# Samples' indexer, key and value steps of a decode layer issued between the k-tiles of projection tiles

## The edit

The samples' indexer steps move between the k-tiles of the first QA tile by a list that all engines follow, together with nine instead of six prompt dots. Their turned pages use PSUM banks 0 and 1 of the second half, and these late dots alternate between two banks instead of four. The samples' score product moves into the second QA tile. Key pages are turned in pairs of samples within QA tiles 4 to 7 and copied back over the pages themselves, and all key dots stand in VA. Probabilities and values move into the first tile of the first head, which is written out ahead of the loop over the other heads. On VectorE the order of the eight top-k pieces changes, and the last piece comes after the samples' queries are packed.

```diff
-DOTS, LATE_DOTS = IH * (QB - 1), (IH - 2) * (QB - 1)
+DOTS, LATE_DOTS = IH * (QB - 1), (IH - 3) * (QB - 1)
...
+TURN, SCORE, DOT = range(3)
+SAMPLE_STEPS = ((0, TURN, 0), (1, TURN, 1), (1, DOT, 39), (2, DOT, 40), (3, DOT, 41), (4, DOT, 42),
+                (5, SCORE, 0), (5, TURN, 2), (6, SCORE, 1), (6, TURN, 3), (7, DOT, 43), (7, DOT, 44),
+                (8, SCORE, 2), (8, TURN, 4), (9, SCORE, 3), (9, TURN, 5), (10, DOT, 45), (10, DOT, 46),
+                (11, SCORE, 4), (11, TURN, 6), (12, SCORE, 5), (12, TURN, 7), (13, SCORE, 6), (13, DOT, 47),
+                (14, SCORE, 7))
...
-        kpages = at("kpages", M0, [P, NS * PAGES, P])
+        kpages = at("kpages", M0, [P, NS, 516])
...
-        kt_b = at("kt_b", R0, [P, 2, CW])
...
+        def dot_bank(j):
+            return j % 4 if j < LATE_DOTS else 2 + j % 2
...
+            def load_pages(first, last):
+                for j in range(first, last):
+                    page = sp.value_load(pt_i[0:1, j:j + 1])
+                    b, g = j // PAGES, j % PAGES
+                    sp.dma_start(kpages[:, b, g * P:(g + 1) * P], cache_k[one(page), :, :].rearrange("a p d -> (a p) d")
+                                 ).then_inc(s_pk if b < NS // 2 else s_pk2, 16)
+                    sp.dma_start(vpages[:, j:j + 1, :], cache_v[one(page), :, :].rearrange("a p d -> p a d")
+                                 ).then_inc(s_pv, 16)
+            for i in range(1, 4):
                 for u in range(4):
                     qa_unit(i, u)
-                    for v in range(3 if u < 2 else 2):
-                        load_page(10 * i + (0, 3, 6, 8)[u] + v - 10, (kpages, cache_k, s_pk), (vpages, cache_v, s_pv))
-            for j in range(30, NS * PAGES):
-                load_page(j, (kpages, cache_k, s_pk), (vpages, cache_v, s_pv))
+                    load_pages(*(32 * (4 * i + u - 4 + e) // 12 for e in range(2)))
...
-                    pe.wait_ge(s_rl, j - 3)
+                    pe.wait_ge(s_rl, j - 3 if j < LATE_DOTS else j - 1)
...
+            def turn_sample_pages(b):
+                if b == 0:
+                    pe.wait_ge(s_pi, 16 * NS * PAGES)
+                pe.wait_ge(s_rl, LATE_DOTS)
+                if b >= 2:
+                    pe.wait_ge(s_sk, b - 1)
+                for g in range(0, PAGES, 2):
+                    last = turn(B[:, b % 2, g // 2 * P:(g // 2 + 1) * P],
+                                ipages[:, PAGES * b + g:PAGES * b + g + 2, :].rearrange("p a d -> p (a d)"), P)
+                last.then_inc(s_st, 1)
...
+                pe.wait_ge(s_sk, b + 1)
+                for half in range(2):
+                    for n, q in enumerate((qis_hi, qis_lo)):
+                        last = mm(G[:, 2 + half, 0:258], q[:, P * b:P * b + P], kis[:, b % 2, half, :],
+                                  start=(b == 0 and n == 0), stop=(b == NS - 1 and n == 1))
+                last.then_inc(s_ss, 1)
+            def sample_steps(k):
+                for at_, what, n in SAMPLE_STEPS:
+                    if at_ == k:
+                        (turn_sample_pages, sample_dots, dot)[what](n)
...
-                if k == 9:
+                if k == 3:
                     pe.wait_ge(s_rl, DOTS)
-                    pe.wait_ge(s_sr, 1)
...
+            tile(TILE_QA, TILE_QA, unit_of(TILE_QA), unit_of(TILE_QA), ready=sample_steps)
+            pe.wait_ge(s_sr, 1)
+            tile(TILE_QA + 1, TILE_QA + 1, unit_of(TILE_QA + 1), unit_of(TILE_QA + 1), ready=sample_scores)
+            def turn_keys(b):
+                if b == 0:
+                    pe.wait_ge(s_scs, 1)
+                    pe.wait_ge(s_pk, 16 * NS * PAGES // 2)
+                if b == NS // 2:
+                    pe.wait_ge(s_pk2, PK20 + 16 * NS * PAGES // 2)
+                if b >= 2:
+                    pe.wait_ge(s_ak, b - 1)
+                for g in range(PAGES):
+                    last = turn(B[:, b % 2, g * P:(g + 1) * P], kpages[:, b, g * P:(g + 1) * P], P)
+                last.then_inc(s_at, 1)
+            def keys_between(t):
+                def ready(k):
+                    if k in (4, 12):
+                        turn_keys(2 * (t - 4) + k // 8)
+                return ready
+            for t in range(2, IH // 2):
+                m = TILE_QA + t
+                tile(m, m, unit_of(m), unit_of(m), ready=keys_between(t) if t >= 4 else None)
...
+            def sample_key_dots(k):
+                if k == 4:
+                    pe.wait_ge(s_qam, 1)
+                    pe.wait_ge(s_ak, NS)
+                if 4 <= k < 4 + NS:
+                    b = k - 4
                     for half in range(2):
                         last = mm(B[0:64, 2 + half, 0:257], qam[:, 64 * b:64 * b + 64],
-                                  kt_b[:, b % 2, 257 * half:257 * half + 257], start=(b == 0), stop=(b == NS - 1))
+                                  kpages[:, b, 257 * half:257 * half + 257], start=(b == 0), stop=(b == NS - 1))
                     last.then_inc(s_aq, 1)
-                if step == 2:
+                if k == 5:
...
+            tile(TILE_VA, TILE_VA, unit_of(TILE_VA), unit_of(TILE_VA), ready=sample_key_dots)
...
+            def sample_outputs(k):
+                if k == 2:
+                    turn_tokens(vt, P, TILE_VA, 2)
+                if k == 5:
+                    turn_sample_probs()
+                if k == 8:
                     pe.wait_ge(s_xd, TAKEN0)
                     pe.wait_ge(s_pv, 16 * NS * PAGES)
-                if k >= PV_FROM:
-                    sample_output(k - PV_FROM)
-            tile(TILE_VA, TILE_VA, unit_of(TILE_VA), unit_of(TILE_VA), between=turn_sample_probs,
-                 ready=sample_outputs_between)
-            sample_output(KT - PV_FROM)
-            turn_tokens(vt, P, TILE_VA, 2)
-            for b in range(KT - PV_FROM + 1, NS):
-                sample_output(b)
-            pe.wait_ge(s_yd, 6)
-            mm(B[:, 1, 0:64], vs[:, :], pown_s[:, :]).then_inc(s_so, 1)
-            with pe.Fori(0, NH) as i:
+                if k >= 8:
+                    b = k - 8
+                    for g in range(PAGES):
+                        mm(B[:, 0, NH * b:NH * b + NH], vpages[:, PAGES * b + g, :], pt_s[:, g, NH * b:NH * b + NH],
+                           start=(g == 0), stop=(g == PAGES - 1))
+            def sample_own_outputs():
+                pe.wait_ge(s_yd, 6)
+                mm(B[:, 1, 0:64], vs[:, :], pown_s[:, :]).then_inc(s_so, 1)
...
+            pe.wait_ge(s_nms, 1)
+            def head(i, first=False):
...
+                head_tile(0, ready=sample_outputs if first else None)
+                if first:
+                    sample_own_outputs()
...
+            head(0, first=True)
+            with pe.Fori(1, NH) as i:
+                head(i)
...
+            def sample_keys_high(b):
                 act.wait_ge(s_st, b + 1)
                 if b >= 2:
                     act.wait_ge(s_ss, b - 1)
                 for half in range(2):
+                    nc.scalar.copy(kis[0:ID, b % 2, half, 0:256], B[half * ID:half * ID + ID, b % 2, 0:256]
                                    ).then_inc(s_kisa, 1)
+            for at_, what, n in SAMPLE_STEPS:
+                if what == TURN:
+                    sample_keys_high(n)
+                elif what == DOT:
+                    dot_rectified(n)
+                    if n == 44:
+                        high(unit_of(TILE_QA) + 3)
             act.wait_ge(s_ss, NS)
             act_fn(relu_s[:, :, :], G[:, 2:4, 0:257], ACT.Relu).then_inc(s_sr, 1)
+            def turned_key(b):
                 act.wait_ge(s_at, b + 1)
+                nc.scalar.copy(kpages[:, b, 0:CL], B[:, b % 2, :])
+                nc.scalar.copy(kpages[:, b, CL:CL + 1], kt[:, NP_ + b:NP_ + b + 1]).then_inc(s_ak, 1)
+            for n in range(unit_of(TILE_QA) + 4, unit_of(TILE_HEAD) + 1):
+                high(n)
+                b = n - unit_of(TILE_QA + 5) - 1
+                if 0 <= b < NS:
+                    turned_key(b)
+            high(unit_of(TILE_HEAD) + 1)
+            high(unit_of(TILE_HEAD) + 2)
             act.wait_ge(s_nms, 1)
             act_fn(p_s[:, :], p_s[:, :], ACT.Exp, bias=st[0:64, 42:43], accum_out=st[0:64, 43:44]).then_inc(s_exps, 1)
+            high(unit_of(TILE_HEAD) + 3)
...
+            for at_, what, n in SAMPLE_STEPS:
+                if what == TURN:
+                    sample_keys_low(n)
+                elif what == DOT:
+                    dot_added(n)
...
+            def query_taken(t):
+                scaled(halves(qa[:, t, :]), TILE_QA + t, (TILE_QA + t) % 2)
+            short, long = (score[:, 0, 0:2 * P], score[:, 1, 0:3 * P]), (score[:, 2, :], score_s[:, :])
+            for t in range(7):
+                if t == 2:
+                    sample_scores_in()
+                take(*(long if 2 <= t < 6 else short))
+                query_taken(t)
+                if t == 5:
```

(143 more changed lines are left out.)

## What the kernel has to compute

```python
h = rmsnorm(x, norm1_g); proj = h @ w_in        # x: (512 + 8) tokens x 2048
qa, ka, va, qi, ki, wi, qr, kr, vr, gr = split(proj)
# 8 attention heads of 128 (one shared key and value head), 16 indexer heads of 64, 8 retention heads of 128
s = einsum('bqhd,bkd->bqhk', qi, ki)                       # indexer
score = einsum('bqhk,bqh->bqk', relu(s), wi) * 64 ** -0.5   # plus the causal mask
_, idx = top_k(score, 128)                                  # chosen keys of each query
p = softmax(qa . k[idx] * 128 ** -0.5); attn = p . v[idx]
# samples: k, v, ki = the gathered pages and the sample's own new row; L = 513
ret = retention(qr, kr, vr, state)
x = x + concat(attn, rmsnorm(ret) * silu(gr)) @ w_out
y = rmsnorm(x + relu(rmsnorm(x) @ w_up) ** 2 @ w_down)
```

## Baseline

| | before |
|---|---|
| median of three runs, us | 2290.96 |
| profiled execution, us | 2292.0 |
| its span, us | 2290.1 |
| TensorE matmul busy | 2244.0 (98%) |
| VectorE busy | 1526.1 (67%) |
| ScalarE busy | 1027.5 (45%) |
| GpSimd busy | 1040.7 (45%) |
| mean granted TensorE clock | 0.993 |

### One profiled run, no edit

One profiled execution on the slowest core, in us unless ns is written; L12 is line 12 of the kernel. 1 busy time (PEld: TensorE's weight loads), 2 busy tenths in 40 slices (PEclk: granted clock), 3 DMA queues, 4 the chain that ended last, 5 costly groups with the idle time before them and its releaser, 6 DMA issues.

```text
span 2290.1 us, 45560 instructions
## 1 busy us (share of the span) xinstructions
PE 2244.0 (98%) x18034; PEld 2198.6 (96%) x18034; DVE 1526.1 (67%) x2094; ACT 1027.5 (45%) x1310; POOL 1040.7 (45%) x793
## 2 busy tenths in 40 slices
PE   8989999999999999999999999999999999999997
PEld 7979899999999899989999999999999999999997
DVE  5779435565555744777777777777766676766687
ACT  5541222233232333556666666666544334444454
POOL 3524233333333554544445544445545445544553
PEclk9999999999999999999999999999999999999998
DMA  6525233333333345356677766677876666655632
GB/s 232 144 62 160 62 85 95 95 88 93 92 88 115 127 121 148 113 145 195 189 203 201 204 192 195 189 201 216 280 244 218 211 205 218 226 183 184 210 112 85
DMA packets 470756, 367.90 MB, mean 161 GB/s; under 512 B 18162, under 2 KB 436146, under 8 KB 470066
## 3 DMA queue, kind: packets, MB, share of 16 engines
q1 hardware_dynamic: 456082, 346.85, 51.3%
q10 hardware_dynamic: 14512, 18.79, 2.5%
HBM read 287.80 MB, written 77.80 MB: 160 GB/s over the span
## 4 chain that ended last, share of the span: by engine, by line
PE 34%; issue 30%; POOL 27%; DVE 4%; DMA 3%; ACT 1%; SPq 0%; POOLq 0%; DVEq 0%; ACTq 0%
PE psum L704 27%; POOL w_lo L665 26%; PE psum L740 6%; DMA w_raw<-in_w_in_dram 2%; PE psum L737 1%; DVE score L1809 0%; DMA raw<-in_w_down_dram 0%; POOL w_lo L636 0%; DMA xr<-x_transposed 0%; DVE a_lo L1948 0%; ACT w_hi L1225 0%; SPq L452 0%; DMA x_transposed<-xr 0%; ACT a_hi L1228 0%; ACT relu_p L1228 0%
## 5 line engine op out<-in xcount | busy, mean ns | idle before, releaser
L665 POOL TENSOR_TENSOR w_lo<-raw,w_hi 128x512 fp32r<-128x512 f32 x512 | 670.7, 1337 | 651.4 <-ACT w_hi L1459 645.6
L740 PE MATMUL psum<-bs,w_hi 128*128 128x260 f32 x3584 | 646.2, 283 | 2.8 <-DVE xr L2203 1.4
L636 POOL TENSOR_TENSOR w_lo<-w_raw,w_hi 128x512 fp32r<-128x512 f32 (+1 forms) x268 | 354.9, 1347 | 572.7 <-ACT w_hi L1225 572.4
L704 PE MATMUL psum<-a_hi,w_hi 128*128 128x260 f32 (+2 forms) x2016 | 584.9, 290 | 6.3 <-DVE a_lo L1716 3.2
L704 PE MATMUL psum<-a_hi,w_lo 128*128 128x260 f32 (+2 forms) x2016 | 577.2, 286 | 0.0
L704 PE MATMUL psum<-a_lo,w_hi 128*128 128x260 f32 (+2 forms) x2016 | 575.7, 286 | 0.0
L740 PEld LDWEIGHTS psum<-bs,w_hi 128*128 128x128 f32 x3584 | 552.2, 188 | 4.1 <-issue 3.4
L740 PE MATMUL psum<-bs,w_lo 128*128 128x260 f32 x1792 | 506.0, 282 | 0.0
L704 PEld LDWEIGHTS psum<-a_hi,w_hi 128*128 128x128 f32 (+1 forms) x2016 | 378.5, 188 | 12.1 <-DVE a_lo L1716 4.3
L704 PEld LDWEIGHTS psum<-a_lo,w_hi 128*128 128x128 f32 (+1 forms) x2016 | 378.2, 188 | 2.6 <-issue 1.9
L704 PEld LDWEIGHTS psum<-a_hi,w_lo 128*128 128x128 f32 (+1 forms) x2016 | 378.2, 188 | 0.0
(11 more groups left out here) (338 smaller groups left out, 3600.0 us busy)
## 6 DMA issues: line engine op xcount, KB each, us to landing
raw<-in_w_up_dram SPq DMA_DIRECT2D x128, 512.0 KB, 6.1
raw<-in_w_down_dram SPq DMA_DIRECT2D x128, 512.0 KB, 4.9
bs<-hidden_blocks SPq DMA_DIRECT2D x56, 1040.0 KB, 8.9
w_raw<-in_w_in_dram SPq DMA_DIRECT2D x100, 512.0 KB, 3.7
hidden_blocks<-hc_hi SPq DMA_DIRECT2D x32, 910.0 KB, 4.6
hidden_blocks<-hc_lo SPq DMA_DIRECT2D x32, 910.0 KB, 8.8
w_raw<-in_w_out_dram SPq DMA_DIRECT2D x32, 512.0 KB, 3.9
x_transposed<-xr ACTq DMA_DIRECT2D x2, 2080.0 KB, 7.2
```

The source lines that it names most:

```text
L636: last = nc.gpsimd.tensor_tensor(w_lo[:, slot, part, 0:cols], w_raw[:, raw, part, 0:cols], w_hi[:, slot, part, 0:cols].bitcast(F32), ALU.s ...
L665: last = nc.gpsimd.tensor_tensor(w_lo[:, ring(n), part, :], raw[:, b, part, :], w_hi[:, ring(n), part, :].bitcast(F32), ALU.subtract)
L704: last_mm = nc.tensor.matmul(out[:, half, :], w[:, slot, k, 0:cols], a[:, k0 + k, tokens], start=(first and k == 0 and part == 0), stop=(l ...
L740: return nc.tensor.matmul(out, lhsT, rhs, start=start, stop=stop, skip_group_check=True)
```

## Expected

TensorE was taken to bound the kernel where the change acts; about 5 us from the samples' indexer block plus 1.7 at the keys gave about 6.7 us off 2290.96, so 2284.3 us, between 2280 and 2289.

## Timing with the edit

The edit saved 0.63% of the run time.

The changed kernel takes 2275.95 us (median of four runs, 2275.85 to 2278.0) against 2291.07 us of the kernel before: 15.1 us less, a ratio of 0.9937 with a 95% interval of 0.9921 to 0.9952.

The account below looks back on a forecast made before the run.

Parts of the forecast that it names:

- TensorE bounds the stretch, and moved work costs the same: From 165 to 240 us TensorE is busy 75.00 of 75.00 us; key dots 8.4, turns 5.0, values 7.6 us cost the same anywhere.
- the reordered top-k on VectorE holds up no tile: In the key tiles VectorE has some 4 us of slack, so its reordered top-k should not hold up a tile.
- one stall stays, at dot 41, for the rectified dot 39: Dot 41 waits for ScalarE to rectify dot 39 after copying both first samples' pages; 2 us allowed.
- The further 0.5 us for smaller stalls: In the chain through ScalarE and VectorE, 0.5 us was allowed for stalls smaller than that at dot 41.
- the block returns about 5 us: Samples' indexer block, 15.28 us: 6.6 us idle plus about 0.9 for the clock, less 2 and 0.5 for stalls.
- 1.7 us at the keys: At the keys only the 1.7 us wait for the packed queries can be saved.
- the change can only return time in which TensorE stands still or runs slowed between tiles: Since TensorE bounds the kernel where the change acts, only such time returns; all moved work is still done.
- later stages pass the gain on: Later stages are TensorE's and pass on the gain of about 6.7 us.
- The rival that did not come: First QA tile: ScalarE and VectorE alternate over 17 items, hold-ups halve the clock, ending near 2296 us; chance of slower 0.07.

## Looking back

### Why the prediction was right in direction and wrong in size

**The main cause.** The gain of 13.2 to 15.1 us (two timings of the changed kernel) has three parts, which show when the change is undone step by step. With the samples' indexer steps put back into one block between tiles, and nothing else undone, the kernel was still 8.9 us faster than the kernel before; with the old list of prompt dots put back as well, 4.9 us. (A prompt dot is one of the indexer's 48 products of queries and keys, numbered from 0.) So issuing the indexer steps between k-tiles is worth 4.3 to 6.2 us, the new list of dots 4.0, and the rest (keys, values and top-k order) 4.9. The forecast had 5, nothing and 1.7 for them. In the first of two traces of each kernel, the stretch from the first page turn to the second QA tile fell from 30.03 to 22.61 us by the first part; and the second took away a wait that has nothing to do with the samples, so that the last QI tile (QI tiles make the indexer's queries) fell from 14.42 to 10.70 us. The kernel before, with only its last six dots issued later in that tile, became 3.5 us faster.

**Right: TensorE bounds the stretch, and moved work costs the same.** The matmul counts are equal, and the key dots, values and key turns cost 8.7, 7.6 and 4.8 us after 8.4, 7.6 and 5.0. As forecast, the reordered top-k on VectorE holds up no tile: from 140 to 300 us TensorE waits for nothing after the change.

**Right: one stall stays, at dot 41, for the rectified dot 39.** It was put at 2 us. TensorE's timeline after the change, with ScalarE's copies and rectified dots ahead of it:

```profile
134.26 0.51 PE L758 MATMUL psum<-k_parts,q_parts 128*128 128x384 f32 x2
137.57 0.74 PE L758 MATMUL psum<-k_parts,q_parts 128*128 128x512 f32 x2 [2.08 <-ACT relu_p L1268]
```

```profile
135.56 1.55 ACT L1370 CAST kis<-psum 64x256 fp32r<-64x256 f32 x4
137.13 0.77 ACT L1268 ACTIVATE relu_p<-psum 128x256 f32<-128x256 f32 x2
```

ScalarE copies both samples' pages until 137.11 and only then rectifies; TensorE had stood still since about 135.5. Counted from the start of the stretch as in the trace of before, that is 142.7 and 141.1, where the forecast had about 142.7 and 141. The further 0.5 us for smaller stalls did not come.

**A little low: the block returns about 5 us.** The changed kernel with the steps back in a block does the same work in this stretch, in 29.92 us; the changed kernel takes 22.61 and 24.07 us in its two traces. That is 7.3 and 5.9 us, and 4.3 to 6.2 by times. Idle time gives 4.8 and 4.9 of it (6.90 us of idle time in the block, 2.08 and 1.99 interleaved), where the forecast had 6.6 less 2.5; busy time gives 2.5 and 0.9 (23.02 us in the block, 20.53 and 22.08 interleaved), where it had 0.9 for the clock. The term was sound.

**Near by luck: 1.7 us at the keys.** From the fifth QA tile to the second tile of head 0 it is 93.41 to 92.10, so 1.3 us in the first traces. Against the second trace of the kernel before it is 2.8, because there the clock fell right behind the samples' own outputs. In four traces without the change's key and value part this stretch took 93.39, 93.41, 94.90 and 94.93 us, in four with it 92.10 to 92.12. So the clock fell there in two of four traces with the values right ahead of the first head's tile and in none of four with them spread over its k-tiles; the forecast has no term for this, and no run tells whether the spreading is what keeps the clock up.

**The step that failed: "the change can only return time in which TensorE stands still or runs slowed between tiles".** Such time was looked for between tiles only; the sum has no term for the QI tiles, although the change alters their list of dots. These are the lines, which the diff in front leaves out:

```diff
-SLOTS_OF_DOTS = (2, 3, 4, 5, 6, 7, 9, 10, 11, 12, 13, 14)
-DOTS_AT = {t: {k: 12 * (t - 4) + n for n, k in enumerate(SLOTS_OF_DOTS)} for t in (4, 5, 6)}
-DOTS_AT[7] = {k: 36 + n for n, k in enumerate((2, 4, 6, 9, 11, 13))}
...
+DOTS_AT = {4: dict(zip((4, 5, 6, 7, 9, 10, 11, 12, 13), range(0, 9))),
...
+           7: dict(zip((2, 4, 6, 9, 11, 13), range(33, 39)))}
```

Yet TensorE stood still inside the last of these tiles; its timeline in the kernel before, at that tile's first dot:

```profile
126.47 0.79 PE L740 MATMUL psum<-k_parts,q_parts 128*128 128x256 f32 x2 [1.90 <-DVE q_parts L1751]
```

Each QI tile makes the queries of two heads, and each head has three dots. In the kernel before the last QI tile begins with dot 36, the first dot of head 12, whose queries come out of the tile that has just ended; ScalarE and VectorE have to split them first, and TensorE waits at k-tile 2. With three dots fewer in the first tile the last one begins with dot 33, of head 11, whose queries are a tile old. Dot 36 stands at k-tile 9, and its row shows no wait:

```profile
127.32 0.40 PE L758 MATMUL psum<-k_parts,q_parts 128*128 128x256 f32 x2
```

That is 3.7 us in the first traces. The first of the four tiles gave 2.0 more with its three dots and a 0.8 us wait, and the first QA tile took those dots on for 1.05 us. With the list of dots changed alone the kernel was 5.2 us faster; with it put back on top of the block 4.0 us slower. The forecast sum of 6.7 with these terms (3.7, 2.0 and -1.05) gives 11.4 us, against the 13.2 to 15.1 that were measured; the rest lies in the third part, 4.9 us by times where the forecast had 1.7.

**Why the wait costs more than its length.** In the first trace of the kernel before the 1.90 us wait was followed by matmuls at half clock (those of 392 columns start 0.33 us apart instead of 0.18), and the tile lost 3.7 us at a mean granted clock of 0.88; in its second trace the same 1.91 us wait was followed by full clock (1.00), and the tile lost 2.1. The Trainium skill ("TensorE: Matmul & The Clock Gate", section "What's actually happening") says that the clock has two levels, that activity releases the throttle, and that the moment of release at the start of a kernel differs from run to run. These traces show the two levels too, and a fall that differs from run to run in the middle of a kernel.

**Also too simple: "later stages pass the gain on".** In the first traces they add 3.3 us. 2.0 of it, in the MLP, is spread: its length was 1335.37 and 1333.64 in two traces of the kernel before, and 1333.34 and 1332.26 in two of the changed one. The other 1.3, in the output projection, stays with the code: 187.6 to 189.7 us in four traces without the change's key and value part, 186.3 to 186.9 in four with it. VectorE's sum for the second tile there waits for a load of the transposed input, and TensorE behind it for VectorE; in the first trace of before:

```profile
PE psum L704 <- DVE xr L2099: 1.3, 1, 1.3
```

This wait is 1.3 to 1.9 us in the four traces without that part, and gone or at most 0.6 us in the four with it. The load's issue, with its time to landing last, in the first traces before and after:

```profile
xr<-x_transposed ACTq DMA_DIRECT2D x1, 2080.0 KB, 8.7
```

```profile
xr<-x_transposed ACTq DMA_DIRECT2D x1, 2080.0 KB, 7.4
```

It takes 8.7 to 9.3 us without that part and 7.4 to 8.0 with it. Why it lands earlier is open; no run changed it by itself. The keys (1.3 to 2.8 us) and this wait are what the traces show of the third part's 4.9 us; what is left of it is open.

**The rival that did not come.** A first QA tile slowed to half clock throughout was the feared case. The clock was 1.00 in one trace of that stretch and 0.93 in the other, where the stretch was 1.45 us longer.

### What to carry to other kernels

Before summing up a reordering, list every wait of TensorE in each tile whose list of work changes, also where the change looks like bookkeeping, and ask of the first item after the move whose data it needs and how old they are. Shifting a list by one group of three dots moved a dependency on the tile just ended from k-tile 2 to k-tile 9 and was worth 2.1 to 3.7 us in that tile, while the interleaving that the change was about was worth 5.9 to 7.3 us by the same traces. Of the idle time in a block between tiles about 4.8 of 6.9 us came back when its chain was spread over one tile; the first link of the chain still stalled (2.1 us).

### What the runs showed of the hardware

A stall has a price that differs between executions of one program. The same wait of 1.9 us at the same instruction made its tile 14.42 us long with a granted clock of 0.88 in one trace of the kernel before and 12.83 us with 1.00 in another; with the steps in a block and the old list of dots in the changed kernel, it was 14.39 us at 0.88.

The clock can also fall without a wait. The first head's first tile in two traces of the kernel before, TensorE busy all the time in both:

```profile
284.04:295.63 11.59, 11.59 (x97) 11.59 (x97) 1.44 (x7) 2.33 (x2) 3.48 (x3) 1.00 0.49 134
```

```profile
284.76:297.88 13.12, 13.12 (x97) 13.12 (x97) 1.43 (x7) 2.33 (x2) 3.48 (x3) 0.87 0.45 116
```

Right ahead of it stand the samples' value products of 8 columns each; TensorE was busy with them and the end of VA for 4.69 of 4.76 us before the slowed tile. Of four traces with this order the tile took 11.6 us in two and 13.1 in two. In the four with the values between the tile's own k-tiles it took 20.43 us each time.

And a wait can come from a stage that no edit touched. The fourth QI tile took 9.43 us in the first trace of the changed kernel and 13.57 us in the second. These are its stretches:

```profile
74.56:83.99 9.43, 9.43 (x55) 9.21 (x55) 8.40 (x18) 3.25 (x5) 5.33 (x5) 1.00 0.67 167
```

```profile
75.36:88.93 13.57, 11.14 (x56) 10.46 (x55) 12.47 (x20) 4.09 (x5) 7.89 (x7) 0.87 0.71 186
```

In the second TensorE waited 2.43 us for VectorE, and the other 1.7 us went with the clock behind it. VectorE's multiplication just ahead, in the first and in the second trace:

```profile
76.21 0.49 DVE L1840 TENSOR_TENSOR ki_dup<-xc,lng 128x320 f32<-128x320 f32 x1
```

```profile
79.28 1.45 DVE L1840 TENSOR_TENSOR ki_dup<-xc,lng 128x320 f32<-128x320 f32 x1
```

In the second GpSimd was splitting weights at the same time (79.03 to 81.85 us), in the first it stood idle until 76.86. That this made the instruction three times as long is likely but not shown: no run changed it by itself. So 4 us of difference between two traces can come from a stage that no edit touched, and a stage is best compared in more than one trace.
